# Fewer expert rows for TensorE in the first 48 of passes 3 and 5 of a two-block transformer kernel

**Profile.** The page is one execution under the profiler, slowest core; times in us unless marked ns, Lnnn a source line. Parts: engine busy times, 40 slices in busy tenths (PEclk is TensorE's granted clock), DMA queues, the critical chain, the costliest instruction groups (busy, mean ns, idle before and its releaser), DMA issues. The chain is left out here.

```text
span 2223.0 us, 17110 instructions
## 1 busy us (share of the span) xinstructions
PE 1513.3 (68%) x5266; PEld 876.3 (39%) x5266; DVE 1453.6 (65%) x3156; ACT 331.9 (15%) x787; POOL 987.9 (44%) x1059
## 2 busy tenths in 40 slices
PE   8988600467655468765764987467666665889997
PEld 7447600223334145322533542264532232655453
DVE  1236899788788855888787578877987666143101
ACT  1220100111111111111111111112310000223101
POOL 0101477677655555776455567644455441000000
PEclk9989855799876689988666999677577877889998
DMA  8335999999999999999999999999999999663771
GB/s 264 79 120 216 400 408 409 401 409 409 381 403 397 404 404 390 408 402 394 396 406 405 385 405 409 389 399 390 319 371 400 398 399 395 213 224 114 257 274 56
DMA packets 268532, 761.67 MB, mean 343 GB/s; under 512 B 21310, under 2 KB 46605, under 8 KB 267802
## 3 DMA queue, kind: packets, MB, share of 16 engines
q0 software_dynamic: 147456, 536.94, 61.6%
q1 hardware_dynamic: 120986, 223.64, 28.3%
HBM read 757.88 MB, written 2.62 MB: 342 GB/s over the span
## 5 line engine op out<-in xcount | busy, mean ns | idle before, releaser
L924 POOL DMA_INDIRECT ROWS<-in_peer_u,IDX x512 | 484.5, 946 | 439.1 <-DVE ROWS L969 292.2
L969 DVE SCALAR_TENSOR_TENSOR ROWS<-ROWS,XP 128x1024 f32<-128x1024 f32 x512 | 607.6, 1215 | 56.8 <-DMA ROWS<-in_peer_u,IDX 49.1
L924 POOL DMA_INDIRECT ROWS<-in_peer_v,IDX x512 | 488.9, 955 | 307.5 <-DVE XP L973 113.8
L973 DVE SCALAR_TENSOR_TENSOR XP<-ROWS,GATE,XP 128x1024 f32<-128x1024 f32 x316 | 406.0, 1285 | 195.4 <-DMA ROWS<-in_peer_v,IDX 191.0
L288 PE MATMUL bank<-ring,XT 128*128 128x512 f32 (+6 forms) x928 | 406.6, 597 | 58.1 <-DMA ring<-in_ffn_w_up 30.0
L288 PE MATMUL bank<-ROWS,DG 128*128 128x512 f32 x774 | 362.3, 624 | 97.8 <-DMA ROWS<-in_peer_v,IDX 92.5
L288 PEld LDWEIGHTS bank<-ring,XT 128*128 128x128 f32 x928 | 191.8, 218 | 252.9 <-issue 183.5
L288 PEld LDWEIGHTS bank<-ROWS,DG 128*128 128x128 f32 x774 | 151.1, 200 | 302.0 <-issue 175.2
L288 PE MATMUL bank<-XT,ring 128*128 128x128 f32 (+2 forms) x1504 | 203.7, 301 | 36.9 <-DMA ring<-in_w_in 19.9
L288 PEld LDWEIGHTS bank<-XT,ring 128*128 128x128 f32 (+1 forms) x1504 | 195.8, 204 | 49.1 <-DMA ring<-in_w_in 20.9
L371 POOL TENSOR_TENSOR stat<-stat,CN 128x1 f32<-128x1 f32 x6 | 3.3, 549 | 342.4 <-DVE stat L1831 137.1
(11 more groups left out here) (386 smaller groups left out, 1475.0 us busy)
## 6 DMA issues: line engine op xcount, KB each, us to landing
ring<-in_peer_w_q SPq DMA_DIRECT2D x16, 2048.0 KB, 19.0
ring<-in_ple_w_gate SPq DMA_DIRECT2D x10, 2048.0 KB, 19.3
ring<-in_ffn_w_gate SPq DMA_DIRECT2D x8, 2048.0 KB, 20.7
ring<-in_ffn_w_up SPq DMA_DIRECT2D x7, 2048.0 KB, 19.4
ring<-in_a_w_in SPq DMA_DIRECT2D x6, 2048.0 KB, 10.2
ring<-in_w_in SPq DMA_DIRECT2D x6, 2048.0 KB, 27.5
ring<-in_ffn_w_down SPq DMA_DIRECT2D x6, 2048.0 KB, 30.8
ROWS<-in_peer_u,IDX POOLq DMA_INDIRECT x512, 12.8
```

The source lines that it names most:

```text
L924: G.indirect_dma_start(ROWBUF[slot(n, c)][:, :], None, tables[table], bass.IndirectOffsetOnAxis(IDX[:, tt, c:c + 1], axis=0)).then_inc(row ...
L969: V.scalar_tensor_tensor(row, row, 1.0, XP[:, :], ALU.mult, ALU.mult, accum_out=ACTV[:, tt, c:c + 1]).then_inc(row_used, 1)
L973: V.scalar_tensor_tensor(XP[:, :], row, gate, XP[:, :], ALU.mult, ALU.add).then_inc(row_used, 1)
```

**Old kernel.**

| | before |
|---|---|
| time, median of 3 (lowest to highest) | 2228.15 us (2225.24 to 2229.12) |
| the profiled execution: its own time, its span | 2224.73 us, 2223.0 us |
| granted TensorE clock, mean | 0.811 |
| TensorE matmul busy | 1513.3 us (68%) |
| VectorE busy | 1453.6 us (65%) |
| GpSimd busy | 987.9 us (44%) |
| ScalarE busy | 331.9 us (15%) |
| moved by DMA | 761.67 MB, mean 343 GB/s |
| of it by the gathers' queue | 536.94 MB |

**Reference program.**

```python
def peer_ffn(x, w_q, sub_keys, u, v):
    q = (xt @ w_q).reshape(T, PEER_HEADS, 2, PEER_HALF)
    s = jnp.einsum('thcd,hcnd->thcn', q, sub_keys).astype(jnp.float32)
    s1, i1 = lax.top_k(s[:, :, 0], K)
    s2, i2 = lax.top_k(s[:, :, 1], K)
...
    def expert_block(args):
        xb, eb, gb = args
        ub = jnp.take(u, eb, axis=0)
        act = jax.nn.gelu(jnp.einsum('thkd,td->thk', ub, xb), approximate=False)
        vb = jnp.take(v, eb, axis=0)
        return jnp.einsum('thk,thkd->td', gb * act, vb)
```

**Change tried.** In passes 3 and 5, of the first 48 rows VectorE takes six of every eight and TensorE two (before, four each); from row 48 on the runs of four alternate as before. TensorE's rows of such a pass go from 64 to 52, VectorE's from 64 to 76. Before each block of queries TensorE adds three rows (before, six), and ScalarE makes the diagonals in the same steps. VectorE takes 14 rows ahead of the selection (before, 10) and 4 ahead of each block of scores (before, 2). The number and the order of the gathers stay.

```diff
         RUN = 4
         SHARED = (1, 3, 5)
+        ROUTED, LIGHT, CHUNK = (3, 5), 48, 3
 
 
         def by_pe(n, c):
 
+            if n in ROUTED and c < LIGHT:
+                return c % (2 * RUN) >= 2 * RUN - 2
             return n in SHARED and c % (2 * RUN) >= RUN
...
-                    gather_some(2)
+                    gather_some(4 if l == 1 else 2)
...
                     if l == 1:
-                        pe_share(beside, 6 * e, 6 * e + 6)
+                        pe_share(beside, CHUNK * e, CHUNK * e + CHUNK)
...
                 if l == 1:
-                    pe_share(beside, 30)
+                    pe_share(beside, 5 * CHUNK)
...
                     if l == 1:
-                        act_share(beside, 6 * e, 6 * e + 6)
+                        act_share(beside, CHUNK * e, CHUNK * e + CHUNK)
...
                 if l == 1:
-                    act_share(beside, 24)
+                    act_share(beside, 4 * CHUNK)
...
-                gather_some(10)
+                gather_some(14 if l == 1 else 10)
```

**Outcome.** Run time stayed within half a per cent, up by 0.20%.

The changed kernel takes 2230.48 us (median of 26 runs), the kernel before 2225.49 us in as many. The ratio is 1.0020, with a 95% interval of 1.0012 to 1.0027: slower by 0.2%, where faster by 0.2% was forecast. The forecast counted down from 2228.15 us, the median of three runs; 26 runs of the same kernel have a median 2.7 us lower. The profiled executions have spans of 2230.0 and 2223.0 us.

The account below looks back on a forecast made before the run. The prediction took the DMA engines to bound passes 3 and 5. From 2228.15 us it took 4.8 us of DMA loss and gave back 0.8 us for a full VectorE: 2224.0 us, 8 times in 10 between 2214 and 2232 us.

Parts of the forecast that it names:

- The bound: Passes 3 and 5: the DMA engines bound the kernel, hardly any compute engine; moved work counts only through bytes not moved.
- The step that failed: Passes 3 and 5: about 60 us of matmuls leave TensorE where it is full, ending most buffer holds; queries come earlier.
- The loss term: DMA running below 409 GB/s: 2.1 us lost in pass 3, 2.7 us in pass 5, at most 4.8 us to gain.
- The rival named in the forecast: VectorE, full late in the pass, holds buffers longer, starving gathers about 5 us per pass: 2238 us; chance of slower 0.17.
- The 0.8 us that the forecast set aside: Late in the pass: 0.8 us given back because VectorE is full there, 9.93 of 10 us.

**Why the prediction was wrong.**

**The bound was read rightly.** The forecast said that the DMA engines bound passes 3 and 5, and that work moved between engines counts only as far as it changes the bytes that they fail to move. The measured times bear that out: 31 us more on VectorE and 20.5 us less on TensorE changed the whole by 5.0 us, and the three stretches in which the DMA rate falls below 409 GB/s add up to 7.2 us more after the change, where the two spans differ by 7.0 us. In further pairs of traces the two differ by up to 4 us. The measured 2230.48 us lies inside the range that the forecast gave, 2214 to 2232 us, but as a rise, for which it had a chance of 0.17.

**The step that failed: "most of its holds on buffers should end, and queries come earlier".** The longest hold did not end, and of the four blocks of queries in pass 3 the third, the one behind which it lies, came later: at 856.96 instead of 855.26 us (the first 1.7 us later too, the second and fourth 3.4 us earlier). TensorE does its rows and queries in one fixed order, and the three rows that it adds ahead of the third queries end with row 38. That row lands when the DMA engines, already full, bring it, whether TensorE has 8 or 18 rows of the pass to add before it. In the kernel before, the rows ahead of these queries ended with row 37, with a wait of 5.26 us; after the change TensorE waited 9.67 us for row 38. The next of its rows, row 39, held its buffer over the queries, and a gather waited 9.23 us for it, exactly as long as one waited for row 38 in the kernel before. All waits of gathers for TensorE in pass 3 fell only from 38.9 to 33.5 us.

**The loss term had the wrong sign.** The forecast was a gain of the 4.8 us that the DMA engines lose by running below 409 GB/s in passes 3 and 5, less 0.8 us for VectorE being full late in a pass. The loss was to fall to 0. Over all of 860 to 900 and 1260 to 1300 us (the dips of the two passes below) it was 5.5 us before and 11.8 us after (13.8 us in a second trace of the changed kernel). During the hold both streams dry up: no buffer is free for a gather, and no weight transfer is issued between 833.47 and 864.30 us (836.89 and 862.60 us before the change), as the third queries have to free one. Behind the hold VectorE, 12.50 us late by its wait for the second scores, which TensorE makes right behind the third queries, adds the first rows of its run of six between selection instructions, about 2 us apart or more, where gathers of the kernel before followed at 1.24 us.

**Main cause of the measured outcome: where TensorE's rows are cut off ahead of its third block of queries, together with the new dealing of the rows.** With row 38 alone moved behind that block, and the dealing and VectorE's load kept, the kernel took 2224.82 us beside 2231.09 us for the changed one: ratio 1.0008 (0.9998 to 1.0018) instead of 1.0026 (1.0014 to 1.0038), and the dips of the two passes fell from 13.8 to 2.8 us. With TensorE on every fourth row instead of on pairs, so that the three rows ahead of that block end with row 35, it took 2222.64 us, 1.0003 (0.9991 to 1.0014). The intervals of the first pair overlap, but the single runs of the two kernels, 8 and 11 on one chip, differ by 5.5 us in their means (2.6 to 8.5 us), and the traces of both repairs show the same mechanism. Letting VectorE take six rows more while it waited for the second scores, with the hold left as it was, gave 1.0018 (1.0007 to 1.0028) and dips of 9.0 us (before: 5.5): by the dips the slow refill is a part, not the whole; its time is not clear of that of the changed kernel. In the kernel before, the same cut behind row 38 costs nothing at the end (0.9998, 0.9989 to 1.0007): there TensorE has rows 36 and 37 to add as well, waited 3.99 us for row 36 and not at all for row 38.

**The rival named in the forecast, VectorE too full late in the pass, isn't what happened.** Its extra 31 us stood in four kernels, and for two of them, the two repairs, the interval of the ratio to the kernel before includes 1. A part of its argument was near, as gathers did wait for VectorE rows between selection instructions: the place is 865 to 878 us, though, where VectorE had been idle for 12.50 us just before. The 0.8 us that the forecast set aside for a full VectorE came from no row, and no run shows it: from 930 to 980 us the DMA engines of the changed kernel lost 0.0 us, as before. TensorE's lower clock isn't the cause either: its mean was 0.811 before and 0.796 in the changed kernel, and 0.798 with row 38 moved, which took the time back.

**Why the repaired kernels gain nothing either.** They lose only 2.8 and 2.5 us from 860 to 900 and from 1260 to 1300 us, 2.7 and 3.0 us less than the kernel before. But they lose it again in two places. Late in pass 3, from 930 to 980 us, their rate falls below 409 GB/s for 2.6 and 3.0 us in sum, where the kernel before loses 0.0; over all of 790 to 1020 us the loss is 5.8 us before, 9.7 us changed, and 5.7 and 5.4 us in the repaired kernels. No buffer is missing there: no gather of 925 to 985 us waits more than 0.7 us for one. The weights of the stage are all issued by 880 us, the next come after 1006 us, and the gathers that run alone meanwhile are issued 1.24 us apart at best, where the engines need 1.28 us for one. That this pace keeps the engines from gaining is a reading of the traces that no run tested. The second place is the start of pass 6, where all four kernels with the new dealing lose more (2.8 to 4.8 us against 1.8). There gathers wait for VectorE's first `u` rows. In the changed kernel VectorE comes to them late, as it waits 5.7 us for TensorE's last rows (before: 3.8); but in the kernel with six more rows ahead of the second scores it doesn't wait for TensorE there, and the loss is 4.2 us. What makes it larger was not isolated.

**What to carry to other kernels.**

Where a transfer stream bounds a stage and two engines free its buffers in a fixed order, an engine with less work need not free them sooner. Here it waited for the next item, and whatever stood behind that item in its program waited too. Look for the last item that the program awaits ahead of other work, and for the first that it leaves in its buffer over that work; move the cut or the dealing so that what the program awaits there has landed by then. In these traces a hold of buffers cost time where the second stream that shares the engines was stopped as well, and a hold of 10.0 us cost 0.5 us while weights flowed, so read the GB/s of short stretches beside the waits.

**What the runs showed of the hardware.**

The 96 matmuls taken from TensorE gave back 20.5 us, only a third of the 60 us that they take at the mean of 624 ns. From 800 to 850 us the granted clock was 1.00 before and 0.83 after:

```profile
800.00:850.00 50.00, 43.57 (x200) 27.24 (x200) 23.32 (x48) 6.59 (x19) 29.05 (x31) 1.00 1.03 402
```

```profile
800.00:850.00 50.00, 34.19 (x168) 22.69 (x166) 31.44 (x54) 2.98 (x9) 28.12 (x30) 0.83 1.03 401
```

The engine now idles between its groups of rows, and falls from 2.4 to 1.2 GHz for part of the time: the four matmuls of row 38, behind the idle 9.67 us, began at a granted clock of 0.50 (852 to 855 us) and took 3.62 us, and four before the change, at 1.00 (from 809 us), took 1.98 us. The Trainium skill, "TensorE: Matmul & The Clock Gate", Part 1: The HAM clock gate, says that an idle array runs at 1.2 GHz and gets to 2.4 GHz by sustained work; the trace agrees, with these numbers.

A gather's row on GpSimd is 0.94 us long, but its data landed 9.6 us (median) after the issue late in pass 3 of the kernel before. The Trainium skill, "Perfetto Trace Analysis", section "DMA Instruction — SWDGE (GPSIMD)", says that the profiler ends such a row when the descriptors are made, not when the data has moved; the trace agrees. With 1.24 us between issues and about 1.28 us to move 524 KB at 409 GB/s, GpSimd hardly catches up after a hold: in the run with ten VectorE rows ahead of the second scores, gathers followed the hold at 1.24 us from 865.87 us on, and the engines still moved only 353 GB/s from 870 to 880 us.
